# Modulation products on GpSimd in the feed-forward layers of a two-network diffusion block

### Which function is being tuned?

```python
# first half: two layers of mixer and feed-forward on x (512 x 1024)
def conv_glu_ffn(x, w_up, conv_w, conv_b, w_down):
    h = causal_depthwise_conv(x @ w_up, conv_w, conv_b)
    gate, val = jnp.split(h, 2, axis=-1)
    return (jax.nn.silu(gate) * val) @ w_down
...
# second half, for each of two layers, c in (latent, context):
#   mod = silu(c) @ w_mod + b_mod        # 1024 -> 3 * 1024
#   its parts scale and shift the normalised input and gate the output
```

### Which lines change?

GpSimd makes the products of a slab with silu(c) for eight blocks of 128 rows and adds them, 15 operations of 128 x 512 (256 columns for each of the two vectors). 16 slabs are done from the start of the first feed-forward layer's first up stage, and 8 from that of the second layer. TensorE sums each accumulator over the partitions, four slabs at a time, with a one-hot column as the weights. It does so at the start of the last down stage of the first layer and of the middle down stage of the second. The matmuls of the slabs in the other stages are gone, and so is their padded silu(c).

```diff
-    def pe_mod(pe, st, n, done=0):
-        for i in range(st["mod"] + done, st["mod"] + done + n):
...
-            pe.wait_ge(mod_loaded[i % 2], 16 * (i // 2 + 1))
-            for half in range(2):
-                for g in range(4):
-                    k = 4 * half + g
-                    c = (k + 1) * MOD_COLS - 2 - 2 * j
-                    mm = pe.matmul(PS[32 * g:32 * g + MOD_COLS, 4 + i % 2, 0:SLAB], SCW[:, c:c + MOD_COLS],
-                                   mod_slab(i)[:, k, :], start=opens and half == 0, stop=half == 1,
-                                   skip_group_check=True)
-            mm.then_inc(mod_used, 1)
+    MACC = ARENA[:, split_at + 4 * KT * SLAB + KT * T:][:, 0:16 * 2 * SLAB].rearrange("p (a b) -> p a b", a=16)
+
+    def mod_group(st):
+        if st.kind == "down" and (st.layer, st.step0) == (0, PARTS[0] + PARTS[1]):
+            return 0
+        if st.kind == "down" and (st.layer, st.step0) == (1, PARTS[0]):
+            return 1
+        return None
+
+    def pool_mod(pool, own, i):
+        row = i - MOD_GROUPS[int(i >= MOD_GROUPS[1])]        # MOD_GROUPS = (0, 16, 24)
+        acc = MACC[:, row, :].rearrange("p (c n) -> p c n", c=2)
+        made = [RST[:, T:2 * T], MODP]
+        pool.wait_ge(mod_loaded[i % 2], 16 * (i // 2 + 1))
+        def product(k):
+            dst = made[k % 2].rearrange("p (c n) -> p c n", c=2) if k else acc
+            wait(pool, mod_step, own.n - (1 if k < 2 else 0))
+            own.mark(pool.tensor_tensor(dst, mod_slab(i)[:, k, :].unsqueeze(1).broadcast_to([P, 2, SLAB]),
+                                        SC[:, k, :].unsqueeze(2).broadcast_to([P, 2, SLAB]), ALU.mult))
+        def add(k):
+            pool.wait_ge(mod_step, own.n - (1 if k + 1 < KT else 0))
+            own.mark(pool.tensor_tensor(acc, acc, made[k % 2].rearrange("p (c n) -> p c n", c=2), ALU.add))
+        product(0)
+        product(1)
+        for k in range(1, KT):
+            if k + 1 < KT:
+                product(k + 1)
+            add(k)
+
+    def pe_mod_rows(pe, group):
+        first, end = MOD_GROUPS[group:group + 2]
+        pe.wait_ge(mod_step, mod_steps(end))
+        wait(pe, sem("mod_out"), group)
+        for j in range((end - first) // 4):
+            for g in range(4):
+                mm = pe.matmul(PS[32 * g:32 * g + 32, 4, :], ONEHOT[:, 3 - j:3 - j + 32], MACC[:, 4 * j + g, :],
+                               start=j == 0, stop=4 * j + 4 == end - first, skip_group_check=True)
+        mm.then_inc(sem("mod_rows"), 1)
...
     def pe_down(pe, st):
-        if takes_ctx(st):
-            pe_mod_sum(pe, 1, 3)
-        pe_mod(pe, st, min(st.mods, 1))
+        group = mod_group(st)
+        if group is not None:
+            pe_mod_rows(pe, group)
...
         pe_split_unit(pe, st, 0, tile_of(HIDH), tile_of(HIDL), (hid_lo, ready), kb=st.n, slots=(1,))
+        if group is not None:
+            pe_mod_sum(pe, group)
         if takes_ctx(st):
             pe_ctxsum(pe, st)
-        pe_mod(pe, st, max(st.mods - 1, 0), 1)
...
+            if st.kind == "up" and st.step0 == 0:          # on GpSimd
+                pool.wait_ge(h_ready, st["hr"])
+                pool.wait_ge(sem("sc_ready"), 1)
+                wait(pool, sem("mod_rows"), st.layer)
+                for i in range(*MOD_GROUPS[st.layer:st.layer + 2]):
+                    pool_mod(pool, own, i)
+                    if i + 2 < MODS:
+                        pool.wait_ge(mod_step, mod_steps(i + 1))
+                        pool.dma_start(mod_slab(i), wm[i + 2, :, :, :]).then_inc(mod_loaded[i % 2], 16)
```

More of the change, by code:

```diff
@@ L32 @@
 MODS = LAYERS * 3 * D // SLAB
-MODS_EVEN = 19
-MOD_COLS = 20
+MOD_GROUPS = (0, 16, MODS)
 NWF = 72 * (KT - 1) + P
@@ L41 @@
           ("da_g", 2), ("ml_conv", 2 * 8 * 4), ("ml_g", 2), ("final_g", 8),
-          ("fox_bf", 1), ("gate_bi", 2), ("gate_bf", 2), ("mod_sum", MOD_COLS)]
+          ("fox_bf", 1), ("gate_bi", 2), ("gate_bf", 2), ("mod_sum", 16)]
 PCOL, _n = {}, 0
@@ L57, in __init__ @@
                  n=0, name="", jobs=(), passes=(), split=False, first=False, final=False, step0=0, apart=False,
-                 era="hybrid", mods=0, keep=False, steps=(), early=0):
+                 era="hybrid", keep=False, steps=(), early=0):
         self.kind, self.base, self.prev = kind, base, prev
@@ L66, in __init__ @@
         self.era = era
-        self.mods, self.early = mods, early
+        self.early = early
         self.keep, self.steps = keep, steps
@@ L115, in add @@
         out.append(Stage(kind, dict(base), out[-1] if out else None, **args))
-        counts = {**counts, "mod": args.get("mods", 0)}
         if "it" in counts:
@@ L152, in plan_stages @@
     norm("H", "load", "mix0_norm")
-    units(["xa", "ga"], at="H", era="even", split=True, first=True, mods=2)
+    units(["xa", "ga"], at="H", era="even", split=True, first=True)
     add("lru", {**full(0, 1, 2, 3, n=2), **free(0, 1, 2, 3, n=2)})
-    units(["cp", "vb", "bp"], at="H", era="even", split=True, mods=3)
-    units(["res", "res"], at="Y", era="even", split=True, final=True, mods=1)
-    norm("H", "res", "ffn_norm0", mods=2)
+    units(["cp", "vb", "bp"], at="H", era="even", split=True)
+    units(["res", "res"], at="Y", era="even", split=True, final=True)
+    norm("H", "res", "ffn_norm0")
     for f in range(2):
@@ L163, in plan_stages @@
             add("down", {"it": 2, "ws": 2, "w8": 4, **full(0, 2, n=2), **free(0, 1, 2, 3, n=2)}, layer=f,
-                n=2 * n, step0=sum(PARTS[:part]), split=True, apart=True, final=part == len(PARTS) - 1,
-                mods=((2, 2, 1), (2, 0, 0))[f][part])
+                n=2 * n, step0=sum(PARTS[:part]), split=True, apart=True, final=part == len(PARTS) - 1)
         if f == 0:
-            norm("H", "down", "mix1_norm", mods=2)
-            units(["u", "q", "k"], at="H", era="odd", split=True, first=True, mods=3)
-            tok(["g", "v"], era="odd", split=True, final=True, mods=1)
+            norm("H", "down", "mix1_norm")
+            units(["u", "q", "k"], at="H", era="odd", split=True, first=True)
+            tok(["g", "v"], era="odd", split=True, final=True)
             add("sgu", {**full(0, 1, 2, 3), **free(0, 1, 2, 3)})
@@ L172, in plan_stages @@
             add("fox", {**full(0, 2, n=8), **free(0, 2, n=8), **full(4, n=16), **free(4, n=16)}, jobs=jobs)
-            assert base["mod"] == MODS_EVEN
-            units(["res", "res"], at="Y", era="odd", split=True, first=True, final=True, mods=1)
-            norm("H", "res", "ffn_norm1", mods=2)
+            units(["res", "res"], at="Y", era="odd", split=True, first=True, final=True)
+            norm("H", "res", "ffn_norm1")
     norm("both", "down", "final_norm")
@@ L236, in plan_stages @@
     add("store", {})
-    assert base["mod"] == MODS, base["mod"]
     for i, st in enumerate(out):
@@ L289, in build @@
     MFWD, MBWD = MASKS[:, 0, :], MASKS[:, 1, :]
-    MODP = MASKS[:, :, :].rearrange("p a b -> p (a b)")
+    MODP = PR[:, 0:4 * P]
     EPSC = sb("EPSC", [P, 2])
-    SCW = sb("SCW", [P, (KT + 1) * MOD_COLS - 2])
-    SC = SCW[:, MOD_COLS - 2:].rearrange("p (a b) -> p a b", b=MOD_COLS)[:, :, 0:2]
+    SC = sb("SC", [P, KT, 2])
+    ONEHOT = sb("ONEHOT", [P, 3 + 32])
     MODT = sb("MODT", [P, LAYERS, 24, 2])
@@ L494, in build @@
     mod_loaded = [sem(f"mod_loaded{s}") for s in range(2)]
-    mod_used, ctx_loaded = sem("mod_used"), sem("ctx_loaded")
+    mod_step, ctx_loaded = sem("mod_step"), sem("ctx_loaded")
     hidden, hid_hi, hid_lo = sem("hidden"), sem("hid_hi"), sem("hid_lo")
@@ L650, in mod_slab @@
         return XC[:, :, :] if i % 2 == 0 else H[:, :, T:TA]
[L652 to L656, removed]
-    def pe_mod(pe, st, n, done=0):
-        for i in range(st["mod"] + done, st["mod"] + done + n):
-            if i == 0:
-                pe.wait_ge(sem("sc_ready"), 1)
-                pe.wait_ge(sem("mod_zero"), 1)
-            pe.wait_ge(mod_loaded[i % 2], 16 * (i // 2 + 1))
-            _, j, opens = mod_rows(i)
-            for half in range(2):
-                for g in range(4):
-                    k = 4 * half + g
-                    c = (k + 1) * MOD_COLS - 2 - 2 * j
-                    mm = pe.matmul(PS[32 * g:32 * g + MOD_COLS, 4 + i % 2, 0:SLAB], SCW[:, c:c + MOD_COLS],
-                                   mod_slab(i)[:, k, :], start=opens and half == 0, stop=half == 1,
-                                   skip_group_check=True)
-            mm.then_inc(mod_used, 1)
@@ L675, in pe_mod_sum, with mod_steps @@
[L675 to L681, removed]
+    def mod_steps(slabs):
+        return (2 * KT - 1) * slabs
+    def mod_group(st):
[4 more added lines that the diff above has]
+        return None
@@ L682, in pe_mod_sum, with act_mod_out @@
+    def pe_mod_sum(pe, group):
+        pe.wait_ge(sem("mod_out"), group + 1)
+        wait(pe, sem("mod_saved"), group)
+        for b in range(4):
+            mm = pe.matmul(PS[:, 5, 16 * b:16 * b + 16], MODP[:, b * P:(b + 1) * P],
```

(71 more changed lines are left out.)

### What did one profiled run look like?

One profiled execution on the slowest core, in us unless ns is written; L12 is line 12 of the kernel. 1 busy time (PEld: TensorE's weight loads), 2 busy tenths in 40 slices (PEclk: granted clock), 3 DMA queues, 4 the chain that ended last, 5 costly groups with the idle time before them and its releaser, 6 DMA issues.

```text
span 2965.5 us, 38348 instructions
## 1 busy us (share of the span) xinstructions
PE 2901.6 (98%) x15438; PEld 2393.2 (81%) x15438; DVE 1477.4 (50%) x2051; ACT 1163.9 (39%) x1856; POOL 146.0 (5%) x199
## 2 busy tenths in 40 slices
PE   9999999999999999999999999999999999999998
PEld 7778888776788887877888788868888788888776
DVE  5655455546463657366252543263455735453454
ACT  5444333526452344146233431173232743341452
POOL 1000000110000000100000300100001000200100
PEclk9999999999999999999999999999999999999999
DMA  5343332331332222210112221311113022321322
GB/s 185 122 158 105 113 128 85 129 130 38 136 107 98 99 87 76 82 54 22 60 43 76 85 68 57 101 60 64 57 64 101 21 82 78 108 91 66 121 75 85
DMA packets 48844, 260.98 MB, mean 88 GB/s; under 512 B 6872, under 2 KB 7904, under 8 KB 24896
## 3 DMA queue, kind: packets, MB, share of 16 engines
q1 hardware_dynamic: 36288, 213.75, 20.8%
q0 software_dynamic: 12416, 45.25, 4.5%
HBM read 250.50 MB, written 4.28 MB: 86 GB/s over the span
## 4 chain that ended last, share of the span: by engine, by line
PE 91%; DVE 4%; ACT 3%; DMA 1%; issue 1%; POOL 0%; SPq 0%; DVEq 0%; ACTq 0%
PE PS L897 15%; PE PS L898 15%; PE PS L899 15%; PE PS L874 7%; PE PS L876 7%; PE PS L875 7%; PE PS L833 3%; PE PS L835 3%; PE PS L834 3%; PE PS L1124 2%; PE PS L1086 1%; PE PS L1197 1%; PE PS L1179 1%; PE PS L1166 1%; PE PS L944 1%
## 5 line engine op out<-in xcount | busy, mean ns | idle before, releaser
L897 PE MATMUL PS<-HHX,WHX 128*128 128x512 f32 (+1 forms) x1440 | 504.6, 350 | 0.4 <-DVE WLX L2409 0.3
L898 PE MATMUL PS<-HL,WHX 128*128 128x512 f32 (+1 forms) x1440 | 503.4, 350 | 0.0
L1680 ACT ACTIVATE WHX<-W 128x2048 fp32r<-128x2048 f32 (+1 forms) x102 | 174.8, 1713 | 560.9 <-DMA W<-in_w 379.2
L899 PE MATMUL PS<-HHX,WLX 128*128 128x512 f32 (+1 forms) x1008 | 350.1, 347 | 0.0
L2409 DVE TENSOR_TENSOR WLX<-W,WHX 128x2048 fp32r<-128x2048 f32 x60 | 137.5, 2292 | 344.9 <-ACT WHX L1680 344.8
L897 PEld LDWEIGHTS PS<-HHX,WHX 128*128 128x128 f32 x1440 | 272.7, 189 | 38.3 <-DVE WLX L2409 1.5
L898 PEld LDWEIGHTS PS<-HL,WHX 128*128 128x128 f32 x1440 | 272.7, 189 | 34.9
L874 PE MATMUL PS<-HH,WH 128*128 128x512 f32 x672 | 261.7, 389 | 0.0
L876 PE MATMUL PS<-HH,WL 128*128 128x512 f32 x672 | 261.7, 389 | 0.0
L875 PE MATMUL PS<-HL,WH 128*128 128x512 f32 x672 | 261.6, 389 | 0.0
L2409 DVE TENSOR_TENSOR WL<-W,WH 128x2048 fp32r<-128x2048 f32 x68 | 155.7, 2290 | 177.8 <-ACT WH L1680 177.7
(11 more groups left out here) (553 smaller groups left out, 5813.8 us busy)
## 6 DMA issues: line engine op xcount, KB each, us to landing
W<-in_w SPq DMA_DIRECT2D x172, 1024.0 KB, 4.8
XC<-in_wm POOLq DMA_DIRECT2D x12, 1024.0 KB, 5.2
H<-in_wm POOLq DMA_DIRECT2D x12, 1024.0 KB, 6.0
W<-in_wb SPq DMA_DIRECT2D x24, 512.0 KB, 3.3
W<-in_w SPq DMA_DIRECT2D x8, 768.0 KB, 4.1
ARENA<-ARENA POOLq DMA_DIRECT2D x32, 128.0 KB, 2.3
ARENA<-mrow SPq DMA_DIRECT2D x12, 256.0 KB, 3.9
PR<-in_nbias POOLq DMA_DIRECT2D x12, 256.0 KB, 3.0
```

Source lines behind the costliest of these rows:

```text
L897: pe.matmul(dst, wh[:, s, c], hi[:, k, t0:t1], start=k == 0, stop=False)
L898: pe.matmul(dst, wh[:, s, c], lo[:, k, t0:t1], start=False, stop=False)
L899: mm = pe.matmul(dst, wl[:, s, c], hi[:, k, t0:t1], start=False, stop=k == kb - 1)
L1680: act.activation(dst[:, s, 0:n], W[:, s, 0:n], ACT.Copy).then_inc(wh_ready[s], 1)
```

### How long did it take before?

| | before |
|---|---|
| median of 3 runs | 2967.27 us (2965.48 to 2967.45) |
| span of the profiled execution, itself one of those runs | 2965.5 us; its time 2965.48 us |
| TensorE busy | 2901.6 us, 98% |
| VectorE busy | 1477.4 us, 50% |
| ScalarE busy | 1163.9 us, 39% |
| GpSimd busy | 146.0 us, 5% |
| TensorE's granted clock, all 40 slices | 9 (90% or more) |
| DMA, mean | 88 GB/s, 260.98 MB |
| chain that ended last | TensorE 91%, VectorE 4%, ScalarE 3% |
| issue of a modulation slab's load on GpSimd (L3077) | 0.55 us (11 of them) and 0.90 us (11) |
| normalised input of the first feed-forward layer all written (L2061, VectorE) | 194.97 us |
| first matmul of the second feed-forward layer; first work of its second down stage | 794.99 us; 1015.63 us |
| VectorE L2409, L2453, L2475 from 797 to 1013 us | 45.8, 9.7 and 9.0 us |

### Faster or slower?

The kernel now needs 1.6% more time.

The kernel with the change takes 3015.42 us (median of 4 runs, 3015.06 to 3019.29), the kernel before beside it 2967.36 us. The ratio is 1.0165 with a 95% interval of 1.0151 to 1.0180: 1.65% or 48 us slower.

What follows compares the result with a forecast made beforehand. The prediction took TensorE to bound the kernel and summed 2967 - 13 (net gain) + 105 (first group's wait) + 13 (second group's wait) = 3072 us, with a range of 3035 to 3120 us.

Steps and rivals of the forecast that it cites:

- TensorE bounds the kernel, and a wait in front of it is paid in full: Whole kernel: TensorE is busy for 98% of the span, so removed work is gained and any wait before it costs fully.
- VectorE operations with two SBUF inputs hold GpSimd up: GpSimd stands still beside such operations: one sum took 3.33 instead of 1.27 us, most of 2.30 us lost.
- The first group is 105 us late: Last down stage of the first feed-forward layer: TensorE idles about 105 us for 16 slabs needing 428 us.
- a window of 323 us: First feed-forward layer: GpSimd may start at 195 us; TensorE asks at 522.7 us less four removed slabs.
- A slab was put at 20.5 us: GpSimd: 15 operations of at least 1.27 us, 19.0 us, plus load issue 0.73 and waits 0.7; 16 slabs take 328 us.
- The blocking was put at 100 us: First feed-forward layer: VectorE operations with two SBUF inputs hold GpSimd up for 95 us, and 5 us more at its start.
- The second group is 13 us late: Second feed-forward layer: 8 slabs take 164 us plus about 64 us of blocking, in a window of 215 us.
- The move itself gives 13 us: TensorE loses 18 counted slabs of 1.06 us, 19 us, and gets 6 us of new matmuls: net gain 13 us.
- The row sums were priced right: TensorE gets six sets of four 512-column matmuls, each set the work of one old slab: 6 us.
- A faster outcome, 2954 us: GpSimd not held up, broadcast products about 1.2 us, both groups in time, only the gain left; faster by over 0.2%: chance 0.05.

### Why was the prediction wrong?

The prediction said 3072 us, slower by 105 us; measured were 3015.42, slower by 48. The direction and the mechanism were right, and the size was off by a factor of two. In the change GpSimd multiplies 16 modulation slabs during the first feed-forward layer (the first group) and 8 during the second layer (the second group), and TensorE then sums their rows. Point by point:

**TensorE bounds the kernel, and a wait in front of it is paid in full: right.** TensorE stood idle for long only once, for 50.9 us, at the start of the last down stage of the first feed-forward layer, until GpSimd had made the sixteenth slab. That wait is the main cause of the loss. With half of GpSimd's products left out the wait was 0 and the kernel took 2963.6 us, 3.5 us less than before the change. The row sums behind the wait also ran at a lower granted clock (0.67 instead of 1.00) and took 5.4 us, against 3.6 us where there was no wait.

**VectorE operations with two SBUF inputs hold GpSimd up: right, and they decide the outcome.** With the weight subtraction of that layer reading its second input from PSUM, and all of GpSimd's work in place, GpSimd ended 61 us earlier and the kernel took 2962.9 us. Without this blocking GpSimd fits into its window (318 us of work in 324). The page "SBUF — State Buffer" of the Trainium skill, section "Who interferes with whom", states that a VectorE instruction with two SBUF inputs contends with a GpSimd instruction that reads SBUF, and one with at most one SBUF input, outside the 2-port perf modes, does not. The trace agrees (a product next to the subtraction took 2.97 instead of 1.04 us, one next to the operation with a PSUM input 1.04 us).

**The first group is 105 us late: this step failed.** It was priced at 428 us of need in a window of 323 us. It took 378.6 us in a window of 328 us, and so came 50.9 us late. Two terms were too large:

- A slab was put at 20.5 us, with each of its 15 operations at no less than 1.27 us, the time of a GpSimd operation with two full inputs. That floor was wrong. A product, which reads silu(c) as one number a partition repeated over 256 columns, takes only 1.04 us, a sum 1.26 us, and so the operations of a slab 17.1 instead of 19.0 us. The issue of a load (0.60 or 0.95 us) and the waits between operations (about 0.6 us a slab, put at 0.7) were near their estimates. A slab alone took 18.3 to 18.6 us. Over 16 slabs that is 33 us less.
- The blocking was put at 100 us, every busy microsecond of those VectorE operations. About 83 us were lost, 17 us less. Where one was followed in the trace, a 2.29 us subtraction cost GpSimd 1.9 us, and the subtraction itself waited 0.5 us for the GpSimd sum under way. That this sharing makes up the whole 17 us is not shown.

The other 5 us are the window. GpSimd began its first product at 189.4 us and TensorE came at 517.1. TensorE had reached the layer 5.7 us earlier than before the change, and so GpSimd could start earlier. The removal of four slabs within the window (4.2 us) was to bring TensorE to its end earlier still, but it came there only 5.6 us earlier than before. The slower matmuls behind the normalisation (8 at a pitch of 0.43 instead of 0.23 us) and four new waits for the low part of the hidden values (2.1 us) took back nearly all of those 4.2 us.

**The second group is 13 us late: wrong.** The same two terms made 228 us of what took 192.5 us (842.7 to 1035.2 us). TensorE asked at 1060.7 us and did not wait.

**The move itself gives 13 us: too much.** Without the wait it gives about 4 us (2967.1 to 2963.6 us with half of the products, to 2962.9 with the subtraction's input in PSUM). The row sums were priced right (3.6 + 1.9 us against 6). What was missed is what the removed slabs had covered. The six in the normalisations had kept TensorE busy; without them it is idle for 3.0 us in a row three times, not 1.1, and the granted clock in the next 10 or 11 us is 0.83, 0.83 and 0.70 on average instead of 1.00: part of the matmuls run at the lower of the clock's two levels, 1.2 instead of 2.4 GHz, and take 0.63 instead of 0.39 us. Putting idle matmuls there restored the clock, and the whole kernel took 3.7 us less. And one slab each had stood in front of the first two down stages of the first layer and the first of the second. There TensorE now waits for the low part of the hidden values instead, six times and 2.9 us in all. The subtraction that makes it slowed down from 0.69 to 1.81 us. With the weight subtraction's input in PSUM, where it took 1.34 us, these waits in the first layer were 1.0 instead of 2.1 us. How much of them is the blocking and how much the missing slab, the runs do not separate. The rest of the 9 us was not taken apart.

The sum with measured terms: 2967.4 - 4 (the move) + 50.9 (the wait) + 1.7 (slow row sums) = 3016 us, against 3015.4 measured.

A faster outcome, 2954 us, had been named for a GpSimd that is not held up and needs 1.2 us an operation. Its condition on speed held, with 1.14 us on average, and its condition on blocking did not. With the weight subtraction out of the way both groups did end in time, but the kernel took 2962.9 us, as the move itself gives about 4 us and not 13.

### What carries over to other kernels?

The main cause here was one wait of 50.9 us for GpSimd, and that wait came from blocking. Before work moves to GpSimd beside a busy VectorE, add up the VectorE operations that read two SBUF inputs in that window: both engines wait for each other there (GpSimd for 83 of its 379 us here), and work that fits on paper (295 us in 328) no longer does. Price each GpSimd operation by its own operand forms, since a broadcast product was 1.04 us and a sum 1.26. And work that fills a wait of TensorE may be worth keeping, as it can hold the clock up: filler matmuls in three such waits took 3.7 us off this kernel.

### What did the runs show of the hardware beyond that?

The blocking goes both ways. VectorE's 128x512 subtraction with two SBUF inputs went from a mean of 0.69 to 1.81 us and the 128x2048 one from 2.29 to 3.11 us while GpSimd worked, and the operations with a PSUM input stayed at 0.75 us. By the page "SBUF — State Buffer" of the Trainium skill, section "SBUF: two separate sides", the shared ports go to whichever operation starts first, and the other blocks until it is done. The trace fits this, with a subtraction that ended 0.53 us late behind a running sum, and the next product then 1.93 us late.

A GpSimd product can be held through several VectorE operations. The first product of the first group took 7.83 instead of 1.05 us. It started while VectorE made eight 128x512 subtractions with two SBUF inputs in a row (4.90 us), with a 2.28 us one right behind them, and ended 0.9 us after the last.

The granted clock behind the 3.0 us gaps was not the same each time. With the subtraction's input in PSUM the matmuls behind the first gap ran at the full clock (0.39 us each, from 185.81 us on) and those behind the second took 0.63 us, while in the kernel after those behind the first gap also took 0.63 us.
